# Head norms of q and k by token, spread back by TensorE, and scores masked and maximised in one instruction

### Which function is being tuned?

```python
def first_block(x, ...):
    for l in range(DEPTH):                       # DEPTH = 2
        x = x + 0.5 * swiglu_ffn(rmsnorm(x, ffn1_norm[l]), ...)
        x = x + mixer(rmsnorm(x, mix_norm[l]), ...)
        ...
```

### What does the change do?

The root of the head norms is now taken for q and k alike on tokens: the means of squares of a pair go to 8 columns of bank 2, ScalarE takes their root into `head_roots`, VectorE takes a reciprocal of 128 x 8, and TensorE spreads it back over the 64 channels of each head by a product of the broadcast column with the identity (`spread_roots`, between the two columns of the pair two further on). VectorE multiplies the rotated pair by what was spread (`scale_heads`, one pair later). The scores need no factor from q any more, and one `tensor_tensor_reduce` adds the mask, multiplies by minus the scale and takes the minimum; ScalarE's exponential takes scale -1. The taps of the convolution in the q stage go from 8 to 6 a pair, in the k stage from 1 to 6.

```diff
--- before.py
+++ after.py
@@ -51,7 +51,7 @@
-TAPS_GLU, TAPS_Q, TAPS_K, TAPS_V, TAPS_HEADS, TAPS_GATES = 8, 8, 1, 6, 6, 10
+TAPS_GLU, TAPS_Q, TAPS_K, TAPS_V, TAPS_HEADS, TAPS_GATES = 8, 6, 6, 6, 6, 10
@@ -251,7 +251,7 @@
         y_tm = kf[:, 0:GT, :].rearrange("p a b -> p (a b)").rearrange("p (a b) -> p a b", a=TT)
         gmix = qf[:, 0:KT, :]
-        q_root = nmax[:, TT * GH:TT * GH + QT * 2 * TT]
+        head_roots = nmax[:, TT * GH:TT * GH + 8 * TT].rearrange("p (b k) -> p b k", b=2)
         used[0] = 0
@@ -357,6 +357,8 @@
         high_ready = sem("high_part_ready")
         hm_full = sem("head_mean_in_psum")
         hm_root = sem("head_root_ready")
+        head_recip = sem("head_reciprocal_root_ready")
+        spread_full = sem("head_roots_spread_in_psum")
         rot_full = sem("rotated_in_psum")
         rot_free = sem("rotation_bank_free")
         qk_ready = sem("q_or_k_pair_ready")
@@ -521,9 +523,11 @@
                             sig if k == KT - 1 else None)
                 slot_done()
-            def column_pair(each=None, frees="pair", order=range(KT)):
+            def column_pair(each=None, frees="pair", order=range(KT), between=None):
                 b = pair_bank(frees)
                 column(half(b, 0), each, order=order)
+                if between is not None:
+                    between()
                 column(half(b, 1), sig=pair_full, order=order)
             def mean_squares():
@@ -611,20 +615,29 @@
                     pe.wait_ge(owed[k], w.next(owed[k]))
                     owed[k] = None
                     if i >= 1:
-                        pe.wait_ge(hm_root, w.next(hm_root))
                         pe.wait_ge(rot_free, w.next(rot_free))
-                    if i < QT // 2:
-                        for c in range(2):
-                            for qt in range(TT):
-                                at = (c * TT + qt) * 2
-                                mm(bank[6][:, at:at + 2], sq_buf[:, i % 2, c * SEQ + qt * P:c * SEQ + (qt + 1) * P],
-                                   tab("mean_head")[:, 0:P:HD], sig=hm_full if (c, qt) == (1, TT - 1) else None)
-                    else:
-                        mm(bank[6][:, :], tab("mean_head"), sq_buf[:, i % 2, :], sig=hm_full)
+                    for c in range(2):
+                        for qt in range(TT):
+                            at = 4 * TT * (i % 2) + (c * TT + qt) * 2
+                            mm(bank[2][:, at:at + 2], sq_buf[:, i % 2, c * SEQ + qt * P:c * SEQ + (qt + 1) * P],
+                               tab("mean_head")[:, 0:P:HD], sig=hm_full if (c, qt) == (1, TT - 1) else None)
                     mm(bank[7][:, :], tab("rot"), z_buf[:, i % 2, :], sig=rot_full)
+                def spread_roots(i):
+
+                    pe.wait_ge(head_recip, w.next(head_recip))
+                    if i >= 1:
+                        pe.wait_ge(qk_ready, w.next(qk_ready))
+                    for c in range(2):
+                        for qt in range(TT):
+                            for par in range(2):
+                                at = (c * TT + qt) * 2 + par
+                                mm(bank[6][par * HD:(par + 1) * HD, (c * TT + qt) * P:(c * TT + qt + 1) * P],
+                                   head_roots[:, i % 2, at:at + 1].broadcast_to([P, HD]), tab("identity"),
+                                   sig=spread_full if (c, qt, par) == (1, TT - 1, 1) else None)
+
                 for i in range(QT):
-                    column_pair()
+                    column_pair(between=(lambda: spread_roots(i - 2)) if i >= 2 else None)
                     if i >= 1:
                         qk_stats(i - 1)
                     if i in (QT // 2, QT - 3):
@@ -633,18 +646,20 @@
                 for i in range(QT // 2):
                     token_pair()
                     if i == 0:
+                        spread_roots(QT - 2)
                         qk_stats(QT - 1)
+                    if i == 1:
+                        spread_roots(QT - 1)
                     if i == 2:
                         mod_cols(3)
-                pe.wait_ge(qk_ready, w.next(qk_ready, QT))
-                w.skip(hm_root, 1)
+                pe.wait_ge(qk_ready, w.next(qk_ready))
                 w.skip(rot_free, 1)
                 def scores(u):
                     hd, qt = u // TT, u % TT
                     p0 = HD * (hd % 2)
                     if u >= 2:
-                        pe.wait_ge(sc_free, w.next(sc_free))
+                        pe.wait_ge(smax, w.next(smax))
                     for g in range(GROUPS):
                         k0, k1 = (0, SEQ) if g == 0 else (qt * P, (qt + 1) * P)
                         at = 0 if g == 0 else SEQ + (g - 1) * P
@@ -673,7 +688,7 @@
                         turns(u - 1)
                     if u >= 2:
                         values(u - 2)
-                pe.wait_ge(sc_free, w.next(sc_free, 2))
+                pe.wait_ge(smax, w.next(smax, 2))
                 for i in range(KT):
                     column_pair()
                     if i == 1:
@@ -1054,11 +1069,8 @@
                 def head_root(i):
                     act.wait_ge(hm_full, w.next(hm_full))
-                    if i < QT // 2:
-                        act_f(q_root[:, 4 * TT * i:4 * TT * (i + 1)], bank[6][:, 0:4 * TT], ACT.Sqrt, bias=tab("eps")
-                              ).then_inc(hm_root, 1)
-                    else:
-                        act_f(root_buf[:, i % 2, :], bank[6][:, :], ACT.Sqrt, bias=tab("eps")).then_inc(hm_root, 1)
+                    act_f(head_roots[:, i % 2, :], bank[2][:, 4 * TT * (i % 2):4 * TT * (i % 2 + 1)], ACT.Sqrt,
+                          bias=tab("eps")).then_inc(hm_root, 1)
                 for i in range(QT):
                     b, free = next_pair()
@@ -1080,7 +1092,7 @@
                 high_parts(state["tile"] + 2)
                 def exponential(u):
-                    act_f(probs[:, u % 2, :], scores_s[:, u % 2, :], ACT.Exp, bias=nmax[:, u:u + 1],
+                    act_f(probs[:, u % 2, :], scores_s[:, u % 2, :], ACT.Exp, bias=nmax[:, u:u + 1], scale=-1.0,
                           accum_out=rsum[:, u:u + 1]).then_inc(p_ready, 1)
                 heads(units, exponential, probs_t, lambda u: 4 * P)
@@ -1485,14 +1497,12 @@
                         some_taps(TAPS_GLU // 2)
                 def q_or_k(i):
-                    gain, dst = ("q", qf) if i < QT // 2 else ("k", kf)
-                    g, t0 = (2 * i % QT) // GT, 2 * i % QT
-                    z, t2, root = z_buf[:, i % 2, :], sq_buf[:, i % 2, :], root_buf[:, i % 2, :]
-                    if i < QT // 2:
-                        w.skip(hm_root, 1)
-                    else:
-                        dve.wait_ge(hm_root, w.next(hm_root))
-                        v.reciprocal(root, root)
+                    gain, g = "q" if i < QT // 2 else "k", (2 * i % QT) // GT
+                    z, t2, root = z_buf[:, i % 2, :], sq_buf[:, i % 2, :], head_roots[:, i % 2, :]
+                    dve.wait_ge(hm_root, w.next(hm_root))
+                    v.reciprocal(root, root).then_inc(head_recip, 1)
+                    if i >= 1:
+                        scale_heads(i - 1)
                     low_parts(state["tile"] + 2)
                     dve.wait_ge(rot_full, w.next(rot_full))
                     v.scalar_tensor_tensor(two(t2), two(bank[7][:, :]), vec(gain + "_gain_swapped", l, g),
@@ -1500,13 +1510,14 @@
                     v.scalar_tensor_tensor(two(z), two(z), vec(gain + "_gain", l, g), rows(tab("cos"), 2),
                                            ALU.mult, ALU.mult).then_inc(dve_link, 1)
                     dve.wait_ge(dve_link, w.next(dve_link))
-                    if i < QT // 2:
-                        v.tensor_tensor(dst[:, t0:t0 + 2, :], two(z), two(t2), ALU.add).then_inc(qk_ready, 1)
-                    else:
-                        v.tensor_tensor(z, z, t2, ALU.add).then_inc(dve_link, 1)
-                        dve.wait_ge(dve_link, w.next(dve_link))
-                        v.tensor_tensor(dst[:, t0:t0 + 2, :], two(z), two(root), ALU.mult).then_inc(qk_ready, 1)
-
+                    v.tensor_tensor(z, z, t2, ALU.add).then_inc(dve_link, 1)
+
+                def scale_heads(i):
+                    dst, t0 = (qf if i < QT // 2 else kf), 2 * i % QT
+                    dve.wait_ge(dve_link, w.next(dve_link))
+                    dve.wait_ge(spread_full, w.next(spread_full))
+                    v.tensor_tensor(dst[:, t0:t0 + 2, :], two(bank[6][:, :]), two(z_buf[:, i % 2, :]), ALU.mult
+                                    ).then_inc(qk_ready, 1)
                 w.skip(pair_full, QT)
                 state["pair"] += QT
@@ -1516,10 +1527,6 @@
                     q_or_k(i)
                     some_taps(TAPS_Q if i < QT // 2 else TAPS_K)
                 mod_copy(3)
-                v.reciprocal(q_root, q_root).then_inc(dve_link, 1)
-                dve.wait_ge(dve_link, w.next(dve_link))
```

(17 more changed lines are left out.)

### Where does the old version spend its time?

How to read it: one execution, slowest core, us unless ns; L and a number is a source line. 1 busy time by engine, 2 the same in 40 slices (tenths; PEclk the granted TensorE clock), 3 DMA queues, 4 the chain that set the end, 5 groups by cost and what they waited for, 6 DMA issues and landing times.

```text
span 2654.0 us, 46365 instructions
## 1 busy us (share of the span) xinstructions
PE 2465.4 (93%) x18418; PEld 2335.8 (88%) x18418; DVE 1715.9 (65%) x2679; ACT 1193.6 (45%) x1720; POOL 50.7 (2%) x100
## 2 busy tenths in 40 slices
PE   7999999989997999998999999898699899797997
PEld 7998978988996999987889999698677799797997
DVE  5557999665554555899856555475643567666776
ACT  5444543354443444453353444345233456444654
POOL 0000000000001000000000000100000000000000
PEclk9999996799998999999599999897655899998999
DMA  6556441255555555644044655542200255343552
GB/s 245 182 182 218 166 173 60 94 185 199 182 182 197 186 183 193 211 160 167 1 174 165 209 182 182 183 159 96 88 1 1 92 186 182 127 160 103 190 180 97
DMA packets 110417, 405.85 MB, mean 153 GB/s; under 512 B 12256, under 2 KB 12384, under 8 KB 109920
## 3 DMA queue, kind: packets, MB, share of 16 engines
q1 hardware_dynamic: 96192, 352.33, 38.4%
q0 software_dynamic: 13824, 50.34, 5.4%
q10 hardware_dynamic: 288, 1.57, 0.2%
HBM read 403.14 MB, written 1.05 MB: 152 GB/s over the span
## 4 chain that ended last, share of the span: by engine, by line
PE 81%; DVE 14%; ACT 2%; DMA 1%; issue 1%; POOL 0%; DVEq 0%; SPq 0%; ACTq 0%
PE bank L478 79%; DVE w_lo L1286 3%; PE bank L594 2%; DVE arena L1447 2%; DVE arena L1495 1%; DMA mod_w_buf<-mod_w 1%; DVE work L1324 1%; DVE arena L1500 1%; DVE arena L1498 1%; DVE rinv L1320 1%; DVE work L1356 0%; DVE arena L1698 0%; DVE h_lo L1314 0%; DVE arena L1506 0%; DVE arena L1508 0%
## 5 line engine op out<-in xcount | busy, mean ns | idle before, releaser
L478 PE MATMUL bank<-h_hi,w_hi 128*128 128x256 f32 (+1 forms) x4016 | 1172.3, 292 | 61.8 <-DVE w_lo L1286 18.4
L478 PE MATMUL bank<-h_lo,w_hi 128*128 128x256 f32 (+1 forms) x4016 | 1154.0, 287 | 0.0
L478 PE MATMUL bank<-h_hi,w_lo 128*128 128x256 f32 (+1 forms) x4016 | 1153.3, 287 | 0.0
L1286 DVE TENSOR_TENSOR w_lo<-w_raw,w_hi 128x1024 fp32r<-128x1024 f32 x663 | 806.1, 1220 | 494.1 <-ACT w_hi L967 493.7
L967 ACT ACTIVATE w_hi<-w_raw 128x1024 fp32r<-128x1024 f32 x663 | 699.6, 1057 | 754.6 <-PE bank L478 752.4
L478 PEld LDWEIGHTS bank<-h_hi,w_hi 128*128 128x128 f32 x4016 | 789.1, 196 | 87.0 <-issue 39.7
L478 PEld LDWEIGHTS bank<-h_lo,w_hi 128*128 128x128 f32 x4016 | 790.6, 197 | 4.5 <-issue 4.3
L478 PEld LDWEIGHTS bank<-h_hi,w_lo 128*128 128x128 f32 x4016 | 789.5, 197 | 0.0
L478 PE MATMUL bank<-hid_hi,w_hi 128*128 128x256 f32 x1056 | 299.2, 283 | 2.3 <-DVE hid_lo L1372 2.3
L478 PE MATMUL bank<-hid_lo,w_hi 128*128 128x256 f32 x1056 | 298.8, 283 | 0.0
L478 PE MATMUL bank<-hid_hi,w_lo 128*128 128x256 f32 x1056 | 298.8, 283 | 0.0
(11 more groups left out here) (204 smaller groups left out, 1896.2 us busy)
## 6 DMA issues: line engine op xcount, KB each, us to landing
w_raw<-weights SPq DMA_DIRECT2D x663, 512.0 KB, 3.2
mod_w_buf<-mod_w POOLq DMA_DIRECT2D x96, 512.0 KB, 5.1
tabs<-shape_tables SPq DMA_DIRECT2D x1, 1748.0 KB, 15.9
work<-v_bias ACTq DMA_DIRECT2D x2, 768.0 KB, 5.0
x<-x_fm SPq DMA_DIRECT2D x1, 1024.0 KB, 4.8
out_fm<-x SPq DMA_DIRECT2D x1, 1024.0 KB, 3.9
vecs<-vectors SPq DMA_DIRECT2D x1, 712.0 KB, 7.6
tabs<-shape_tables SPq DMA_DIRECT2D x1, 65.0 KB, 4.8
```

Source lines behind the costliest of these rows:

```text
L478: ins = pe.matmul(o, lhs, rhs, start=start, stop=stop, skip_group_check=share)
L1286: v.tensor_tensor(w_lo[:, n % SPLIT, :], w_raw[:, n % RAW, :], w_hi[:, n % SPLIT, :].bitcast(F32), ALU.subtract).then_inc(lo_ready[n % SPL ...
```

### What were the times without the change?

| what | value |
|---|---|
| median of 3 runs | 2653.8 us (2653.03 to 2657.31) |
| profiled execution: its own time, its span | 2655.9 us, 2654.0 us |
| busy TensorE, VectorE, ScalarE | 93%, 65%, 45% of the span |
| chain that ended last | PE 81%, DVE 14%, ACT 2% |
| 400 to 410 us (v of layer 0) | 86 products, TensorE busy 10.00 us, clock 1.00 |
| one unit of heads on VectorE, in the chain | 0.92 us masking and scaling (three instructions), 0.69 us maximum |
| one unit of heads on TensorE, in the chain | 1.05 us transposes, 3.60 us scores and values |
| rotation products, 128x512 fp32 | 36 instructions, 18.1 us (two instructions a product) |

### Faster or slower?

New time over old: 1.0035, so close to no change.

The changed kernel takes 2662.5 us (median of 7, 2658.2 to 2667.2) against 2654.0 us: 1.0035 times the time before, 95% interval 1.0026 to 1.0043, so about 9 us slower. The profiled execution took 2661.8 us, its span is 2660.0 us.

The account below looks back on a forecast made before the run. TensorE was to set q and k pairs at 8.55 us, VectorE waiting. Per mixer q +6.3, k -0.5, modulation +3.1, idle stretch -5 and -2, heads -1.7 gave +0.2 us, twice: no change, 2654 us, range 2636 to 2674.

Parts of the forecast that it names:

- TensorE was called nearly as full as VectorE in the q part: First mixer, q part: both engines bound a pair at 7.5 us; in the k part VectorE alone does.
- The spreading was put at 1.05 us a pair: q and k pairs: 16 TensorE instructions at 0.064 us, giving pairs of 8.55 us; q +6.3, k -0.5 us a mixer.
- The products for the modulation: k part: six modulation tiles that hid under VectorE now stand in the open, +3.1 us a mixer.
- The idle stretch ahead of v: Before v, TensorE busy 5.0 of 10 us, clock 0.82: closes, -5 us and about -2 for the clock, per mixer.
- The heads were to gain only at their start: Heads: TensorE busy throughout at half clock, 4.65 us a unit, so only the first two units gain, -1.7 us.
- The way to a faster kernel: Heads: clock stays up, 1.4 us a unit over 15 units, some 20 us a mixer, 2614 us; faster 0.36.
- a much slower one: q and k: spreading products do not overlap, each of 24 pairs costs 0.85 us more, 2674 us; slower 0.33.

### Why the time came out 9 us longer, and what the prediction had wrong

The main cause: the products that spread the head roots cost TensorE 1.20 us in each pair of q and k (eleven of the twelve in each of two mixers; those of the twelfth pair fall into v), and TensorE sets the pace there. With these products left out in all pairs but the first of each mixer, and every wait kept, the kernel took 0.9943 of the time before; with them it takes 1.0035. That is about 24 us, 20 pairs at 1.20 us. With the two first pairs, which kept their products, the spreading costs some 26 us (an estimate), and all the rest of the change is worth some 17 us, so that about 9 us are left.

The prediction of no change (2654 us, with a range up to 2674 us) had the main mechanism right and came out low by some 9 us. It did not commit itself to a direction: its chances stood almost level, faster 0.36 and slower 0.33. Point by point:

- **TensorE was called nearly as full as VectorE in the q part. Right.** A q pair took 7.50 us before and 7.50 us with the spreading left out, when the chain of waits ran over TensorE alone. So freeing VectorE could not shorten q, and whatever TensorE gained showed in full: eight more products a pair added another 0.93 us.
- **The spreading was put at 1.05 us a pair. Too low, 1.20 us.** It was priced per instruction, from the modulation products, which use 32 columns of weights and run side by side at 0.064 us (16 of them are 1.02 us, not 1.05). The spreading's instructions came at nearly that pace, 1.09 us from the first to the last, and some 0.11 us more goes at the group's edges. A single product already costs 0.55 us, each of the next seven 0.094 us, the next eight 0.117 us each. Over the 22 pairs of q and k the miss is 3.3 us. The Trainium skill, page "TensorEngine Tiling (Array Packing)", section "Key Properties", says that a change of tiling mode drains TensorE; the fixed part fits that, and so does it that moving the spreading next to other fp32 products left a pair at 8.7 us, but no run here separates the drain from the rest of the 0.55 us.
- **The products for the modulation, groups of weight tiles that TensorE takes between pairs and that hid under VectorE before, were to come into the open at 3.1 us a mixer. Too low, about 4.7 us measured.** Two groups of three tiles stand in the stretch, and a third of two that was overlooked: the pairs beside them took 10.33, 10.32 and 10.13 us instead of 8.70. The miss is about 3 us in two mixers.
- **The idle stretch ahead of v was to close, -7 us a mixer. It closed, but not all came through.** v took 38.1 and 36.8 us before in the two mixers and takes 33.3 us after, a gain of 4.8 and 3.5 us. VectorE holds v now, and the sum had left VectorE out of v. With the taps put back alone v took 31.6 us, so the moved taps cost 1.7 us a mixer, 3.4 us in two: six taps instead of one follow the last k pair and make VectorE 2.0 us later at its first evacuation of v. The spreading of the last pair, which falls into v, costs nothing there: v took 33.3 us with its products left out, TensorE waiting 1.2 us in their place, and 33.3 us with twice as many. What keeps v 0.5 and 1.8 us short of the forecast with the taps put back no run shows; the last pair's spreading, 1.2 us if TensorE's work then counts in full (an estimate), would be about the size.
- **The heads were to gain only at their start, -1.7 us. Right, -2.0 us (10.74 to 8.75 us).** Their steady pace is 4.65 us a unit, with the merged instruction and with the three old ones alike, because TensorE works without a pause at 0.50 of its clock while VectorE is busy only about 6.3 of 10 us.
- **The way to a faster kernel, the clock of the heads staying up, did not happen.** TensorE still stands idle between v and the heads, the clock falls to 0.64 in that stretch and stays at 0.50. The way to a much slower one, spreading products that do not overlap (1.9 us a pair), did not happen either.

By stretches, in two mixers: q and k came out 5.5 us longer than forecast (11.6 us a mixer instead of 8.9), v 5.7 us, the start of the heads 0.6 us shorter, and the end of the heads with the first gates, which the forecast left out, 1.2 us shorter. That is 9.4 us, against 9.7 us measured in the mixers and 0.4 us forecast. The two large misses point the same way; the range held because it was wide enough for both, not because they made up for each other.

One rival fell clearly: that the new hand-over from ScalarE's root over VectorE's reciprocal to TensorE makes TensorE wait. With the products gone and both waits in place TensorE ran at 7.50 us a pair, its pace before.

### What carries over to other kernels?

Before moving work from VectorE to TensorE, measure TensorE's bare pace in that stage, from one repeated row to the next, and not by busy shares: here it stood at its bound of 7.50 us although the chain ran through VectorE. Price a short group of products of another shape with a fixed part and not by its pace alone: here the first cost 0.55 us and the next seven 0.094 us each. And when an engine is relieved in one stage and given other work in exchange, look at what it does last in that stage: the taps were free between the pairs of k, but those behind the last pair stood ahead of the first evacuation of v and held it up.

### What did the hardware show that was not expected?

- One fp32 product with 64 columns of weights put among full-width ones cost 0.55 us; seven more beside it cost 0.094 us each, and for the group of eight it made no difference whether the neighbours were fp32r or fp32 products (8.70 and 8.71 us a pair).
- The merged mask, scale and maximum of 128 x 512 out of PSUM took 0.69 us, where three instructions and a maximum took 0.92 + 0.69 us; a read of the accumulator of 0.08 us follows it.
